# RG-LRU channels taken as skewed pairs of generators between the mLSTM pieces of a Hymba-style trunk

## Chip, cores and metric

One Trainium2 chip, 8 cores, all running the same program (core i works on batch entry i mod 4, so every batch entry is computed twice). The metric is the device time in microseconds of the slowest core. Lower is better.

## What is computed

Two layers over a sequence of 4096 positions with 1024 features. Each layer normalises, projects into five pieces, mixes them in two groups (RG-LRU, a gated linear recurrence per channel, and a chunked mLSTM with 4 heads), and projects back:

```python
for l in range(DEPTH):                      # DEPTH = 2
    h = rms_norm(x, norm_g[l]) * (1 + scale) + shift
    rg_x, rg_z, ml_x, ml_o, ml_z = split(h @ w_in[l])
    y_rg = rglru(conv(rg_x)) * silu(rg_z)
    y_ml = mlstm_branch(ml_x, ml_o) * silu(ml_z)
    x = x + gate * (concat(y_rg, y_ml) @ w_out[l])
# rglru: r = sigmoid(x@w_a + b_a); i = sigmoid(x@w_x + b_x)
#        log_a = -8 * r * softplus(-lam); a = exp(log_a)
#        u = sqrt(1 - exp(2*log_a)) * (i * x);  h_t = a_t*h_(t-1) + u_t
# mlstm: per head and chunk of 128: scores q k^T with decay weights, plus the
#        carried 256x256 state C; then C = decay*C + (weighted k)^T v
```

## The kernel before

Features lie on partitions: a layer's activations are 8 chunks of 128 partitions x 256 positions (T = 256). The sequence is walked in 16 tiles of 256 positions, and each tile goes through the two layers, so there are 32 steps that run one after the other with the same instructions. Every weight is streamed from memory in each step, in pieces of 2048 KB (bf16 in SBUF) through a ring of three slots: pieces 0 to 4 are the five parts of w_in, 5 the small weights, 6 and 7 the halves of w_out. The order of loads is 0, 1, 2, 5, 3, 4, 6, 7; `release` frees a slot and issues the next load from the POOL queue, which waits there until the last matmul that read the slot is done.

A step has three stages. First the norm, the projections of pieces 0, 1, 2, the mLSTM convolution and the q, k, v products. Then the stage that the change touches, called here the mixed stage: it begins after the small gate instructions (`dec`, L566) and ends where the square `sq` of all of `cell` (L775) starts on ScalarE. Last the mLSTM output norm and the projection with w_out (L776 to L812).

Three kinds of work are interleaved in the mixed stage by the order in which the program emits it. Each engine executes its own instructions in just this order, and waits on semaphores of the others:

- **RG-LRU**, in ten parts that I call S1 to S10: S1 builds four diagonal matrices for a channel chunk (two on ScalarE, two on VectorE, L498); S2 convolves with them on TensorE and ScalarE writes `bX`; S3 casts to `xcb` (VectorE), does two matmuls a chunk and an Exp of each on ScalarE (`bR`, `bI`); S4 is their Ln and S5 their Exp; S6 the Exps into `bA` and `bM` and a product into `bI`; S7 the Ln and S8 the Exp of `bM`; S9 the product of `bI` and `bM` and the recurrence (`tensor_tensor_scan`, L756); S10 stores the carried state `rgh` (ScalarE) and writes `yT` (VectorE). Before, each part is done for four chunks (`NB = 4` buffers) at once and the eight chunks are two batches, L703 to L763. S4 with S5 and S7 with S8 are one part each there, so that a batch has 7 gaps.
- **mLSTM**, 8 items (2 chunks of 128 positions x 4 heads), each in four pieces. A1 (L578): score and k, v matmuls into `psS`, `psVK`; for items 0 and 4 also `ml_prep` (L570), an f32 matmul of 512 columns and its Exp `eb`. A2 (L595): `wT`, `vx` (ScalarE), `qs` and `nbc` (POOL), `kw`, `pT` (VectorE, `kw` after `vx`). B1 (L609): all matmuls into `psND` and `psC`. B2 (L630): `rec` as an Abs on ScalarE, then on VectorE the update of `C`, a max, a small update, the reciprocal, the cast to `Cb`, and `cell`. `psND` is one bank, so B1 of an item waits for `cell` of the item before it. The list `ml_sched` (L650) is A1(0), A2(0), then for i from 1 to 7: A1(i), B1(i-1), A2(i), B2(i-1), then B1(7), B2(7): 32 pieces. `ml_emit(n)` emits the next n.
- **Fills**, F0 to F7 (`fill_pair`, L670): each does two chunks of the projections with pieces 3 and 4, 16 matmuls of 256 columns, and then on ScalarE two Exps from PSUM, two Lns and two Exps; from F4 on VectorE also writes `zsm` twice. F3 is followed by `release` of piece 3 (load of piece 6), F7 by that of piece 4 (load of piece 7), the end of the stage by that of piece 5 (load of piece 0 of the next step).

General matmul results share three PSUM banks in turn (`gen_bank`, L254). `per_gap` (L702) is 3: after every part of a batch, three pieces of mLSTM and one fill are emitted, until both are used up.

Of the kernel before, what the change touches and what calls it, by code (L numbers as in the profile page):

```python
# [9 lines left out]
ALU = mybir.AluOpType  # L10
AF = mybir.ActivationFunctionType
# [98 lines left out]
def build_nc(nt=NT, nl=NL, dbg=None):  # L110
# [18 lines left out]
    with contextlib.ExitStack() as es:  # L129
# [39 lines left out]
        NB = 4  # L169
        bX = SB("bX", [128, NB, T], F32)  # L170
        bR = SB("bR", [128, NB, T], F32)
        bI = SB("bI", [128, NB, T], F32)
        bA = SB("bA", [128, NB, T], F32)
        bM = SB("bM", [128, NB, T], F32)
        bX_b = [Buf("bX%d" % i) for i in range(NB)]
        bR_b = [Buf("bR%d" % i) for i in range(NB)]
        bI_b = [Buf("bI%d" % i) for i in range(NB)]
        bA_b = [Buf("bA%d" % i) for i in range(NB)]
        bM_b = [Buf("bM%d" % i) for i in range(NB)]
# [79 lines left out]
        def ACT(out, in_, func, reads, writes, bias=None, scale=None):  # L259
            kw_ = {}  # L260
            if bias is not None:
                kw_["bias"] = bias
            if scale is not None:
                kw_["scale"] = scale
            return fw.op("act", lambda e: e.activation(out=out, in_=in_, func=func, **kw_), reads, writes)  # L265

        def TT(eng, out, in0, in1, op, reads, writes):
            return fw.op(eng, lambda e: e.tensor_tensor(out=out, in0=in0, in1=in1, op=op), reads, writes)  # L268
# [145 lines left out]
        try:  # L414
# [4 lines left out]
          for sidx, (ti, l) in enumerate(steps):  # L419
# [94 lines left out]
              for bt in range(2):  # L514
                  cs = [bt * NB + ci for ci in range(NB)]
# [5 lines left out]
                  for hf in range(2):  # L521
                      sl = slice(2 * hf, 2 * hf + 2)
                      ACT(bX[:, sl, :], bR[:, sl, :], AF.Exp, bR_b[sl], bX_b[sl], scale=-1.0)
                  for hf in range(2):
                      sl = slice(2 * hf, 2 * hf + 2)
                      ACT(bX[:, sl, :], bX[:, sl, :], AF.Ln, bX_b[sl], bX_b[sl], bias=1.0)
                  for hf in range(2):
                      sl = slice(2 * hf, 2 * hf + 2)
                      ACT(bX[:, sl, :], bX[:, sl, :], AF.Exp, bX_b[sl], bX_b[sl], scale=-1.0)
                  for hf in range(2):  # L530
                      sl = slice(2 * hf, 2 * hf + 2)
# [117 lines left out]
              ml_sched = []  # L649
# [11 lines left out]
              def ml_emit(n):  # L661
                  for _ in range(n):
                      if ml_pos[0] < len(ml_sched):
                          f_, a_ = ml_sched[ml_pos[0]]
                          f_(a_)
                          ml_pos[0] += 1
# [3 lines left out]
              def fill_pair():  # L670
                  k = fill_pos[0]
                  if k >= 8:
                      return
                  fill_pos[0] += 1
                  piece = 3 if k < 4 else 4
                  c0 = (k % 4) * 2
                  banks = []
                  for c in (c0, c0 + 1):
                      banks.append(win_chunk(piece, c))
                  outs = []  # L680
                  for ii, c in enumerate((c0, c0 + 1)):
                      pb, pbb = banks[ii]
                      if piece == 3:
                          o_, ob_ = sgo[:, c, :], sgo_b[c]
                      else:
                          o_, ob_ = tmp[ii][1][:], tmp_b[ii][1]
                      outs.append((o_, ob_))
                      ACT(o_, pb[:, 0:T], AF.Exp, [pbb], [ob_], scale=-1.0)
                  for (o_, ob_) in outs:
                      ACT(o_, o_, AF.Ln, [ob_], [ob_], bias=1.0)  # L690
                  for (o_, ob_) in outs:
                      ACT(o_, o_, AF.Exp, [ob_], [ob_], scale=-1.0)
                  if piece == 4:
                      for ii, c in enumerate((c0, c0 + 1)):
                          pb, pbb = banks[ii]
                          TT("dve", zsm[:, c, :], pb[:, 0:T], outs[ii][0], ALU.mult, [pbb, outs[ii][1]], [zsm_b[c]])
                  if k == 3:
                      release(sidx, 3)
                  if k == 7:
                      release(sidx, 4)  # L700

              per_gap = max(1, (len(ml_sched) + 13) // 14)  # L702
              for bt in range(2):  # L703
                  cs = [bt * NB + ci for ci in range(NB)]
                  for ci, c in enumerate(cs):
                      diag_build(ci, c, O_RCW)
                  ml_emit(per_gap)
                  fill_pair()
                  for ci, c in enumerate(cs):
                      pb, pbb = conv_mm(ci, c, rgx, rgx_b)  # L710
                      ACT(bX[:, ci, :], pb[:, 0:T], AF.Identity, [pbb, par_b], [bX_b[ci]], bias=pcol(l, O_RCB)[:, c:c + 1])
                  ml_emit(per_gap)
                  fill_pair()
                  for ci, c in enumerate(cs):
                      CP("dve", xcb[:, ci, :], bX[:, ci, :], [bX_b[ci]], [xcb_b[ci]])
                  gb = []
                  for ci, c in enumerate(cs):
                      pr, prb = gen_bank()
                      MM(pr[:, 0:T], w_a3[:, c, :], xcb[:, ci, :], True, True, [swb, xcb_b[ci]], [prb])
                      ACT(bR[:, ci, :], pr[:, 0:T], AF.Exp, [prb, par_b], [bR_b[ci]], scale=-1.0, bias=dv[:, l, c:c + 1])  # L720
                      pi_, pib = gen_bank()
                      MM(pi_[:, 0:T], w_x3[:, c, :], xcb[:, ci, :], True, True, [swb, xcb_b[ci]], [pib])
                      ACT(bI[:, ci, :], pi_[:, 0:T], AF.Exp, [pib, par_b], [bI_b[ci]], scale=-1.0, bias=dv[:, l, 8 + c:9 + c])
                  ml_emit(per_gap)
                  fill_pair()
                  for hf in range(2):
                      sl = slice(2 * hf, 2 * hf + 2)
                      ACT(bR[:, sl, :], bR[:, sl, :], AF.Ln, bR_b[sl], bR_b[sl], bias=1.0)
                      ACT(bI[:, sl, :], bI[:, sl, :], AF.Ln, bI_b[sl], bI_b[sl], bias=1.0)
                  for hf in range(2):  # L730
                      sl = slice(2 * hf, 2 * hf + 2)
                      ACT(bR[:, sl, :], bR[:, sl, :], AF.Exp, bR_b[sl], bR_b[sl], scale=-1.0)
                      ACT(bI[:, sl, :], bI[:, sl, :], AF.Exp, bI_b[sl], bI_b[sl], scale=-1.0)
                  ml_emit(per_gap)
                  fill_pair()
                  for ci, c in enumerate(cs):
                      ACT(bA[:, ci, :], bR[:, ci, :], AF.Exp, [bR_b[ci], par_b], [bA_b[ci]], scale=dv[:, l, 24 + c:25 + c])
                      ACT(bM[:, ci, :], bR[:, ci, :], AF.Exp, [bR_b[ci], par_b], [bM_b[ci]], scale=dv[:, l, 32 + c:33 + c])
                  for hf in range(2):
                      sl = slice(2 * hf, 2 * hf + 2)  # L740
                      TT("dve", bI[:, sl, :], bI[:, sl, :], bX[:, sl, :], ALU.mult, bI_b[sl] + bX_b[sl], bI_b[sl])
                  ml_emit(per_gap)
                  fill_pair()
                  for hf in range(2):
                      sl = slice(2 * hf, 2 * hf + 2)
                      ACT(bM[:, sl, :], bM[:, sl, :], AF.Ln, bM_b[sl], bM_b[sl], scale=-1.0, bias=1.0)
                  for hf in range(2):
                      sl = slice(2 * hf, 2 * hf + 2)
                      ACT(bM[:, sl, :], bM[:, sl, :], AF.Exp, bM_b[sl], bM_b[sl], scale=0.5)
                  ml_emit(per_gap)  # L750
                  fill_pair()
                  for hf in range(2):
                      sl = slice(2 * hf, 2 * hf + 2)
                      TT("dve", bI[:, sl, :], bI[:, sl, :], bM[:, sl, :], ALU.mult, bI_b[sl] + bM_b[sl], bI_b[sl])
                  for ci, c in enumerate(cs):
                      fw.op("dve", lambda e: e.tensor_tensor_scan(out=bM[:, ci, :], data0=bA[:, ci, :], data1=bI[:, ci, :],  # L756
                                                                  initial=rgh[l][:, c:c + 1], op0=ALU.mult, op1=ALU.add),
                            [bA_b[ci], bI_b[ci], rgh_b[l][c]], [bM_b[ci]])
                  ml_emit(per_gap)
                  fill_pair()  # L760
                  for ci, c in enumerate(cs):
                      CP("act", rgh[l][:, c:c + 1], bM[:, ci, T - 1:T], [bM_b[ci]], [rgh_b[l][c]])
                      TT("dve", yT[:, c, :], bM[:, ci, :], zsr[:, c, :], ALU.mult, [bM_b[ci], zsr_b[c]], [yT_b[c]])  # L763
              ml_emit(len(ml_sched))
              while fill_pos[0] < 8:
                  fill_pair()
# [9 lines left out]
              for h in range(4):  # L776
# [8 lines left out]
                  for dc in range(2):  # L785
                      c = 2 * h + dc
# [106 lines left out]
```

How the kernel before makes its waits and increments, by code:

```python
    def _wait(self, e, key, val):  # L48
        if self.seen[e].get(key, 0) >= val:
            return
        self.eng[e].wait_ge(self.sems[key], val)
        self.seen[e][key] = val
# [16 lines left out]
    def op(self, e, ins_fn, reads=(), writes=(), signal=True):  # L69
        xr = [b for b in reads if b.excl]
        if xr:
            reads = [b for b in reads if not b.excl]
            writes = list(writes) + xr
        self.deps(e, reads, writes)
        ins = ins_fn(self.eng[e])
        n = self.cnt[e] + 1
        if signal:
            ins.then_inc(self.sems[e], 1)
            self.cnt[e] = n
        for b in writes:
            b.lw = (e, n)
            b.rd = {}
        for b in reads:
            if b.rd.get(e, 0) < n:
                b.rd[e] = n
        return ins
# [1 line left out]
    def dma(self, q, key, out, in_, reads=(), writes=()):  # L88
        if key not in self.sems:
            self.sems[key] = self.nc.alloc_semaphore("d_" + key)
            self.cnt[key] = 0
        self.deps(q, reads, writes)
        ins = self.eng[q].dma_start(out=out, in_=in_)
        v = self.cnt[key] + 16
        ins.then_inc(self.sems[key], 16)
        self.cnt[key] = v
        for b in writes:
            b.lw = (key, v)
            b.rd = {}
        for b in reads:
            if not b.norec:
                b.rd[key] = v
        return ins
```

## Time and profile before

| | us |
|---|---|
| median of 2 runs | 6546.89 (6543.22 to 6550.57) |
| profiled execution, slowest core | 6510.97, span 6509.9 |
| spans of the 8 cores | 6455.6 to 6509.9 |
| TensorE busy in the span | 3881.3 |
| ScalarE busy | 3212.2 |
| VectorE busy | 2708.6 |
| GpSimd busy | 1173.1 |

The chain of work that ended last is 40% TensorE, 19% issue, 18% ScalarE, 14% VectorE, 8% DMA. No engine is near full use. The mean granted TensorE clock is 0.759 of full speed on this core. The 32 steps look alike, so that one step is read in detail: the one whose mixed stage runs from 3044.2 to 3141.2 us.

### The profile page before, as it was taken

What the parts mean: (1) busy time and instruction counts of PE and PEld (TensorE: products, weight loads), DVE (VectorE), ACT (ScalarE), POOL (GpSimd) and SP (SyncE); (2) the same over time, 40 slices, a digit from 0 to 9 for tenths busy, and PEclk for the clock granted to TensorE, in tenths of its full rate; (3) what the DMA queues carried; (4) which work ended last, traced back from release to release, by engine and by line L of the source; (5) the groups of instructions that cost most, each with busy time, mean ns of one, the idle gap of its engine ahead of it and who ended that gap; (6) DMA issues with size and microseconds to landing.
All of it is one profiled execution on the core that took longest, in us unless ns stands there. A gap on an engine that the chain in (4) does not pass through costs nothing.

```text
span 6509.9 us, 93200 instructions; the slowest of 8 cores (6455.6 to 6509.9 us)
## 1 busy us (share of the span) xinstructions
PE 3881.3 (60%) x26496; PEld 2706.9 (42%) x26496; DVE 2708.6 (42%) x6899; ACT 3212.2 (49%) x8678; POOL 1173.1 (18%) x1876
## 2 busy tenths in 40 slices
PE   8655655656556565565656556555565655566565
PEld 8543443434334343344434344343343433444343
DVE  0334443444434344443444434444443444434444
ACT  0454554545455454554544555454544545545454
POOL 0121211112121111221111212121211211212121
PEclk9877777777677777777777777777777777777777
DMA  4666456674465663565664556663656645656743
GB/s 164 90 92 108 73 79 95 93 113 77 76 101 86 104 104 66 91 99 93 95 100 73 89 93 99 108 88 69 104 85 98 104 85 76 100 92 92 117 73 64
DMA packets 549729, 603.41 MB, mean 93 GB/s; under 512 B 176240, under 2 KB 307568, under 8 KB 549232
## 3 DMA queue, kind: packets, MB, share of 16 engines
q0 software_dynamic: 502784, 538.49, 54.3%
q1 hardware_dynamic: 46448, 58.95, 3.2%
q8 instruction: 231, 3.78, 0.2%
q14 instruction: 266, 2.18, 0.1%
HBM read 1119.06 MB, written 16.78 MB: 174 GB/s over the span
## 4 chain that ended last, share of the span: by engine, by line
PE 40%; issue 19%; ACT 18%; DVE 14%; DMA 8%; ACTq 1%; DVEq 0%; POOL 0%; SPq 0%; POOLq 0%
PE psg L287 30%; DMA ring<-w_in 5%; ACT tmp L265 4%; PE psM L287 4%; PE psND L287 3%; DMA xT_sb<-xT 3%; ACT bM L265 2%; ACT bX L265 2%; ACT dg L265 2%; DVE tmp L276 2%; DVE C L276 2%; ACT bR L265 1%; DVE yT L268 1%; DVE cell L268 1%; ACT sq L265 1%
## 5 line engine op out<-in xcount | busy, mean ns | idle before, releaser
L287 PE MATMUL psg<-hb,ring 128*128 128x256 bf16 x10240 | 1538.3, 311 | 240.4 <-ACT hb L265 119.2
L287 PEld LDWEIGHTS psg<-hb,ring 128*128 128x128 bf16 x10240 | 1125.5, 112 | 628.9 <-issue 376.2
L287 PE MATMUL psg<-yT,ring 128*128 128x256 bf16 x4096 | 604.4, 305 | 114.8 <-DVE yT L268 110.2
L287 PEld LDWEIGHTS psg<-yT,ring 128*128 128x128 bf16 x4096 | 442.2, 109 | 259.4 <-issue 171.9
L287 PE MATMUL psND<-pT,vx 128*128 128x128 bf16 x512 | 138.2, 277 | 644.9 <-DVE cell L268 640.8
L265 ACT ACTIVATE tmp<-psg 128x256 f32<-128x256 f32 x640 | 236.7, 376 | 573.3 <-PE psg L287 557.7
L265 ACT ACTIVATE tmp<-tmp 128x256 f32<-128x256 f32 x1152 | 436.6, 414 | 109.7 <-DVE yT L268 55.5
L272 DVE TENSOR_SCALAR kw<-psVK,wst 128x256 bf16<-128x256 f32 x256 | 123.3, 481 | 802.8 <-ACT vx L280 789.9
L93 POOL DMA_DIRECT2D ring<-w_in x160 | 148.1, 926 | 1691.0 <-DMA xT_sb<-xT 899.9
L265 ACT ACTIVATE sq<-xT_sb 128x256 bf16<-128x256 f32 x256 | 96.0, 410 | 626.5 <-DMA xT_sb<-xT 361.2
L268 DVE TENSOR_TENSOR zsr<-psg,tmp 128x256 f32<-128x256 f32 x256 | 108.7, 424 | 591.6 <-ACT tmp L265 591.6
L287 PEld LDWEIGHTS psND<-pT,vx 128*128 128x128 bf16 x512 | 62.4, 122 | 686.1 <-issue 683.4
L272 DVE TENSOR_SCALAR dg<-ident,pv_sb 128x128 bf16<-128x128 bf16 x1024 | 205.8, 253 | 317.7 <-ACT dg L265 314.8
L93 POOL DMA_DIRECT2D ring<-w_out x64 | 61.0, 953 | 1491.3 <-PE psg L287 1491.3
L287 PE MATMUL psg<-mlx,dg 128*128 128x256 bf16 x1024 | 190.7, 349 | 219.2 <-DVE dg L272 152.9
L265 ACT ACTIVATE sgo<-psg 128x256 f32<-128x256 f32 x256 | 98.3, 384 | 451.9 <-PE psg L287 451.9
L265 ACT ACTIVATE dg<-ident,pv_sb 128x128 bf16<-128x128 bf16 x1024 | 311.9, 389 | 0.0
L287 PE MATMUL psg<-mxc,ring 128*128 128x256 bf16 x1024 | 219.6, 381 | 108.7 <-ACT qkv L280 80.3
L287 PE MATMUL psM<-sq,inv 128*128 128x256 bf16 x384 | 114.7, 318 | 283.2 <-ACT sq L265 282.7
L287 PE MATMUL psg<-sq,inv 128*128 128x256 bf16 x256 | 59.7, 413 | 363.7 <-ACT sq L265 363.7
L268 POOL TENSOR_TENSOR qs<-qkv,eb 128x256 bf16<-128x256 bf16 x256 | 176.3, 689 | 475.9 <-PE psND L287 272.4
L265 ACT ACTIVATE sq<-cell 128x256 bf16<-128x256 f32 (+1 forms) x160 | 114.4, 715 | 276.9 <-DVE cell L276 267.4
(127 smaller groups left out, 8275.5 us busy)
## 6 DMA issues: line engine op xcount, KB each, us to landing
ring<-w_in POOLq DMA_DIRECT2D x160, 2048.0 KB, 19.9
ring<-w_out POOLq DMA_DIRECT2D x64, 2048.0 KB, 14.2
ring<-w_ada SPq DMA_DIRECT2D x12, 2048.0 KB, 9.3
xT_sb<-xT SPq DMA_DIRECT2D x32, 512.0 KB, 5.8
ring<-ml_w_q POOLq DMA_DIRECT2D x128, 128.0 KB, 10.2
ring<-ml_w_k POOLq DMA_DIRECT2D x128, 128.0 KB, 10.2
ring<-ml_w_v POOLq DMA_DIRECT2D x128, 128.0 KB, 10.2
oT<-cell SPq DMA_DIRECT2D x16, 1024.0 KB, 6.8
```

The source lines that it names most:

```text
L93: ins = self.eng[q].dma_start(out=out, in_=in_)
L265: return fw.op("act", lambda e: e.activation(out=out, in_=in_, func=func, **kw_), reads, writes)
L268: return fw.op(eng, lambda e: e.tensor_tensor(out=out, in0=in0, in1=in1, op=op), reads, writes)
L272: return fw.op(eng, lambda e: e.tensor_scalar(out=out, in0=in0, scalar1=s1, scalar2=None, op0=op0), reads, writes)
L276: return fw.op("dve", lambda e: e.scalar_tensor_tensor(out=out, in0=in0, scalar=scalar, in1=in1, op0=op0, op1=op1), reads, writes)
L287: return fw.op("pe", lambda e: e.matmul(out, lhsT=lhsT, rhs=rhs, start=start, stop=stop), reads, writes, signal=signal)
```

## The change

The two batches of four chunks become four generators of two chunks (`rg_gen2(k)`, chunks 2k and 2k+1, in the two halves of the same four buffers). A generator has ten parts, S1 to S10 (S4, S5, S7 and S8 are parts of their own). A scheduler advances at most two generators in turn; the second starts when the first has done four parts. After every part of a generator one piece of mLSTM is emitted (before: three after a part of four chunks), and after every fourth part one fill. The instructions, their shapes and their number are the same; only the order of emission differs.

```diff
-              per_gap = max(1, (len(ml_sched) + 13) // 14)
-              for bt in range(2):
-                  cs = [bt * NB + ci for ci in range(NB)]
-                  for ci, c in enumerate(cs):
+              def rg_gen2(k):
+                  h_ = k % 2
+                  sl = slice(2 * h_, 2 * h_ + 2)
+                  prs = [(2 * h_, 2 * k), (2 * h_ + 1, 2 * k + 1)]
+                  for ci, c in prs:
                       diag_build(ci, c, O_RCW)
-                  ml_emit(per_gap)
-                  fill_pair()
+                  yield
...
+                  ACT(bR[:, sl, :], bR[:, sl, :], AF.Ln, bR_b[sl], bR_b[sl], bias=1.0)
+                  ACT(bI[:, sl, :], bI[:, sl, :], AF.Ln, bI_b[sl], bI_b[sl], bias=1.0)
+                  yield
+                  ACT(bR[:, sl, :], bR[:, sl, :], AF.Exp, bR_b[sl], bR_b[sl], scale=-1.0)
+                  ACT(bI[:, sl, :], bI[:, sl, :], AF.Exp, bI_b[sl], bI_b[sl], scale=-1.0)
+                  yield
...
+                  yield
+                  for ci, c in prs:
                       CP("act", rgh[l][:, c:c + 1], bM[:, ci, T - 1:T], [bM_b[ci]], [rgh_b[l][c]])
                       TT("dve", yT[:, c, :], bM[:, ci, :], zsr[:, c, :], ALU.mult, [bM_b[ci], zsr_b[c]], [yT_b[c]])
+
+              SKEW = 4
+              pending = list(range(4))
+              active = []
+              adv = 0
+              while pending or active:
+                  if pending and len(active) < 2 and (not active or active[0][1] >= SKEW):
+                      active.append([rg_gen2(pending.pop(0)), 0])
+                  for ent in list(active):
+                      try:
+                          next(ent[0])
+                          ent[1] += 1
+                      except StopIteration:
+                          active.remove(ent)
+                      ml_emit(1)
+                      adv += 1
+                      if adv % 4 == 0:
+                          fill_pair()
               ml_emit(len(ml_sched))
               while fill_pos[0] < 8:
                   fill_pair()
```

## Rows read from the trace of the kernel before

**Rows 1.** Stretches: start:end, length, busy us (and instructions) per engine, granted clock, DMA
```profile
254.00:352.60 98.60, 50.80 (x332) 34.71 (x331) 50.26 (x127) 54.72 (x157) 19.10 (x31) 0.71 0.38 65
3044.20:3141.20 97.00, 49.61 (x332) 34.19 (x332) 50.20 (x127) 54.72 (x157) 19.08 (x31) 0.73 0.40 65
6378.80:6474.20 95.40, 49.73 (x332) 34.20 (x332) 49.49 (x127) 54.73 (x157) 18.30 (x30) 0.73 0.25 45
```

**Rows 2.** Waits, whole span: who waited for whom, us in total, times, longest
```profile
PE psND L287 <- DVE cell L268: 640.8, 127, 8.0
```

**Rows 3.** Timeline of TensorE in one mixed stage: start, duration, instruction, idle before it
```profile
3053.89 0.22 PE L287 MATMUL psND<-pT,vx 128*128 128x128 bf16 x1
...
3054.67 1.91 PE L287 MATMUL psg<-hb,ring 128*128 128x256 bf16 x16
...
3062.09 0.31 PE L287 MATMUL psND<-pT,vx 128*128 128x128 bf16 x1
...
3074.15 0.27 PE L287 MATMUL psND<-pT,vx 128*128 128x128 bf16 x1 [7.61 <-DVE cell L268]
...
3096.54 0.27 PE L287 MATMUL psND<-pT,vx 128*128 128x128 bf16 x1 [1.75 <-DVE cell L268]
...
3097.95 3.62 PE L287 MATMUL psg<-hb,ring 128*128 128x256 bf16 x16
...
3109.09 0.27 PE L287 MATMUL psND<-pT,vx 128*128 128x128 bf16 x1 [6.39 <-DVE cell L268]
```

**Rows 4.** Timeline of ScalarE in the same stage
```profile
3046.52 0.58 ACT L265 ACTIVATE eb<-psg 128x512 f32<-128x512 f32 x1
...
3052.85 1.77 ACT L265 ACTIVATE bX<-psg,pv_sb 128x256 f32<-128x256 f32 x4
...
3056.95 1.32 ACT L265 ACTIVATE sgo<-sgo 128x256 f32<-128x256 f32 x4
3058.95 0.47 ACT L265 ACTIVATE bR<-psg,dv 128x256 f32<-128x256 f32 x1 [0.68 <-PE psg L287]
...
3061.46 0.52 ACT L265 ACTIVATE bI<-psg,dv 128x256 f32<-128x256 f32 x1
...
3067.60 0.62 ACT L265 ACTIVATE bR<-bR 128x512 f32<-128x512 f32 x1
...
3071.75 0.26 ACT L265 ACTIVATE rec<-psND 128x128 f32<-128x128 f32 x1
...
3080.42 0.50 ACT L265 ACTIVATE bA<-bR,dv 128x256 f32<-128x256 f32 x1
...
3083.61 0.35 ACT L280 CAST vx<-psVK 128x256 bf16<-128x256 f32 x1
...
3103.17 0.46 ACT L280 COPY rgh<-bM 128x1 f32<-128x1 f32 x4
3103.53 2.44 ACT L265 ACTIVATE dg<-ident,pv_sb 128x128 bf16<-128x128 bf16 x8
```

**Rows 5.** Timeline of VectorE in the same stage
```profile
3058.05 0.89 DVE L281 CAST xcb<-bX 128x256 bf16<-128x256 f32 x4
...
3096.97 1.28 DVE L268 TENSOR_TENSOR bI<-bI,bM 128x512 f32<-128x512 f32 x2
3098.18 2.67 DVE L756 TENSOR_TENSOR_SCAN bM<-bA,rgh,bI 128x256 f32<-128x256 f32 x4
...
3103.07 0.76 DVE L268 TENSOR_TENSOR zsm<-psg,tmp 128x256 f32<-128x256 f32 x2 [1.38 <-ACT tmp L265]
...
3106.41 0.74 DVE L276 SCALAR_TENSOR_TENSOR C<-C,dec,psC 128x512 f32<-128x512 f32 x1
...
3117.85 0.48 DVE L272 TENSOR_SCALAR kw<-psVK,wst 128x256 bf16<-128x256 f32 x1 [1.71 <-ACT vx L280]
```

**Rows 6.** The chain that ended last, after that stage: start, us, what
```profile
3152.51 3.79 PE psg L287 x17
...
3169.24 25.56 DMA ring<-w_in
```

More of the change, by code:

```diff
@@ L700, in fill_pair @@
                       release(sidx, 4)
-              per_gap = max(1, (len(ml_sched) + 13) // 14)
-              for bt in range(2):
-                  cs = [bt * NB + ci for ci in range(NB)]
-                  for ci, c in enumerate(cs):
+              def rg_gen2(k):
[3 more added lines that the diff above has]
+                  for ci, c in prs:
                       diag_build(ci, c, O_RCW)
-                  ml_emit(per_gap)
-                  fill_pair()
-                  for ci, c in enumerate(cs):
+                  yield
+                  for ci, c in prs:
                       pb, pbb = conv_mm(ci, c, rgx, rgx_b)
                       ACT(bX[:, ci, :], pb[:, 0:T], AF.Identity, [pbb, par_b], [bX_b[ci]], bias=pcol(l, O_RCB)[:, c:c + 1])
-                  ml_emit(per_gap)
-                  fill_pair()
-                  for ci, c in enumerate(cs):
+                  yield
+                  for ci, c in prs:
                       CP("dve", xcb[:, ci, :], bX[:, ci, :], [bX_b[ci]], [xcb_b[ci]])
-                  gb = []
-                  for ci, c in enumerate(cs):
+                  for ci, c in prs:
                       pr, prb = gen_bank()
@@ L723, in build_nc @@
                       ACT(bI[:, ci, :], pi_[:, 0:T], AF.Exp, [pib, par_b], [bI_b[ci]], scale=-1.0, bias=dv[:, l, 8 + c:9 + c])
[L724 to L733, printed above, removed]
@@ L734, in build_nc @@
-                  ml_emit(per_gap)
-                  fill_pair()
-                  for ci, c in enumerate(cs):
+                  yield
[4 more added lines that the diff above has]
+                  ACT(bI[:, sl, :], bI[:, sl, :], AF.Exp, bI_b[sl], bI_b[sl], scale=-1.0)
@@ L737, in build_nc @@
+                  yield
+                  for ci, c in prs:
                       ACT(bA[:, ci, :], bR[:, ci, :], AF.Exp, [bR_b[ci], par_b], [bA_b[ci]], scale=dv[:, l, 24 + c:25 + c])
                       ACT(bM[:, ci, :], bR[:, ci, :], AF.Exp, [bR_b[ci], par_b], [bM_b[ci]], scale=dv[:, l, 32 + c:33 + c])
-                  for hf in range(2):
-                      sl = slice(2 * hf, 2 * hf + 2)
-                      TT("dve", bI[:, sl, :], bI[:, sl, :], bX[:, sl, :], ALU.mult, bI_b[sl] + bX_b[sl], bI_b[sl])
@@ L742, in build_nc @@
[L742 to L755, printed above, removed]
+                  TT("dve", bI[:, sl, :], bI[:, sl, :], bX[:, sl, :], ALU.mult, bI_b[sl] + bX_b[sl], bI_b[sl])
+                  yield
+                  ACT(bM[:, sl, :], bM[:, sl, :], AF.Ln, bM_b[sl], bM_b[sl], scale=-1.0, bias=1.0)
+                  yield
@@ L756, in build_nc @@
+                  ACT(bM[:, sl, :], bM[:, sl, :], AF.Exp, bM_b[sl], bM_b[sl], scale=0.5)
+                  yield
+                  TT("dve", bI[:, sl, :], bI[:, sl, :], bM[:, sl, :], ALU.mult, bI_b[sl] + bM_b[sl], bI_b[sl])
+                  for ci, c in prs:
                       fw.op("dve", lambda e: e.tensor_tensor_scan(out=bM[:, ci, :], data0=bA[:, ci, :], data1=bI[:, ci, :],
@@ L758, in build_nc @@
                             [bA_b[ci], bI_b[ci], rgh_b[l][c]], [bM_b[ci]])
-                  ml_emit(per_gap)
-                  fill_pair()
-                  for ci, c in enumerate(cs):
+                  yield
+                  for ci, c in prs:
                       CP("act", rgh[l][:, c:c + 1], bM[:, ci, T - 1:T], [bM_b[ci]], [rgh_b[l][c]])
                       TT("dve", yT[:, c, :], bM[:, ci, :], zsr[:, c, :], ALU.mult, [bM_b[ci], zsr_b[c]], [yT_b[c]])
+              SKEW = 4
[15 more added lines that the diff above has]
+                          fill_pair()
               ml_emit(len(ml_sched))
```

## Prediction, made before the changed kernel was run

> **What bounds the kernel now.** I read the page first: no engine is busy for more than 60% of the span, and the chain that ended last changes hands all the time. So the kernel is bound by the order in which engines wait for one another, and that has to be read in the stage that is changed. The second view is busy time by stretch. A mixed stage takes 98.6, 97.0 and 95.4 us in the first, the fifteenth and the last of the 32 steps [rows 1], half of a step. In its 97 us ScalarE works 54.7, VectorE 50.2 and TensorE 49.6: nobody is full. The third view, the waits, names the largest one inside the stage: TensorE stands before B1 until `cell` of the item before is written, 640.8 us in 127 waits [rows 2]. The fourth, the timelines of the three engines side by side, shows how one such round runs.
>
> From B1's first matmul: B1, then the 16 matmuls of the fill, then ScalarE's six instructions of the fill, which can't end before TensorE has ended. I call this the trip, and take it from B1's start to the next instruction of ScalarE. It took 4.4 us from B1(0) at 3053.89 to the end of the `sgo` group at 3058.27, 5.5 from B1(1) at 3062.09 to 3067.60, 6.3 from B1(2) at 3074.15 to 3080.42, and 6.6 from B1(4) at 3096.54 to 3103.17 [rows 3, 4]. The work is the same; the clock isn't: the fill of 3054.67 took 1.91 us, at 2.4 GHz, that of 3097.95 took 3.62, at 1.2, and the stage's mean is 0.73 of full [rows 1, 3]. The two long trips began behind idle time of TensorE (7.61 and 1.75 us, the latter the second wait in a row). After the trip come the RG-LRU instructions that stand in ScalarE's queue, then `rec`, then VectorE up to `cell`: 2.1 us from the end of `rec` (3072.01) to B1(2), or 2.7 us from the start of the `C` update (3106.41) to B1(5) if VectorE is late [rows 3 to 5].
>
> **The change.** It removes, adds and resizes no instruction; DMAs and their queue keep their order among themselves. All of the effect is in who stands behind whom. I number the parts of the four generators g0 to g3 as the scheduler emits them. Piece 4i+4 is B1(i) for i up to 6, and fill Fi is emitted right behind it. Then follow, each behind one part: A2(i+1), B2(i), A1(i+2), B1(i+1). So in the new order every B2(i) stands behind its own fill and two parts, seven times in seven. Before, B2 came in the same gap as its B1, ahead of the fill's ScalarE work, for items 0, 3, 6 and 7, and only the other four had a fill and a part of four chunks between. The parts are half as long now; the fill isn't.
>
> Prices per part of two chunks, from groups that took [rows 4, 5]: `dg` 2.44 for eight, so S1 1.2; `bX` 1.77 for four, S2 0.9; gate Exps from 3058.95 to 3061.46 for seven intervals, 0.36 each, S3 1.45; `bR`/`bI` from 3067.60 to 3071.75 for eight, 0.52 each, S4 and S5 1.04, S7 and S8 0.52; `bA`/`bM` from 3080.42 to 3083.61 for eight, S6 1.6; `rgh` 0.2; `vx` 0.35, `rec` 0.3. On VectorE a product 0.6, a scan 0.67, `zsm` 0.8 for two. From the cast to `xcb` (3058.05) to the first gate Exp (3058.95) 0.9. `kw` is 0.48 and starts when `vx` ends; with `pT` I take 0.7.
>
> Loop i is B1(i) to B1(i+1): a trip and what stands behind it.
> Loops 0 and 5 (S5, S1): S5 1.04, `vx` 0.35, then VectorE does `kw` and `pT`, waits for ScalarE's second pair of diagonals and builds its own until 1.8 us after `vx`, and needs the 2.7 us: 5.9 each. Loop 3 has S7 instead of S5: 5.4.
> Loops 1 and 6 (S7, S3): 0.52 + 0.35 + 0.7 + 0.9 + 1.45 + 0.3 + 2.1 = 6.3 each.
> Loop 2 (S9, S5): `vx` 0.35, S5 and `rec` 1.35, 2.1: 3.8.
> Loop 4 (S9, S3) is the bad one: VectorE has `zsm` 0.8, the product 0.6 and two scans 1.3 ahead of `wT`, `kw`, `pT` 1.0, then 0.9 + 1.45 + 0.3 + 2.1: 8.4.
> Sum 42.0. What stands after `rec` (S6, S2 and so on, at most 2.5 us) is hidden under VectorE's 2.1 and the next trip.
> The trips: the first follows steady matmul work, 4.4. The other six begin cold, but each has a convolution, gates or A1 a little ahead of it, as the trip of 5.5 had; I take 5.9, between 5.5 and 6.3. That is 39.8.
> Ahead of B1(0): `eb` ends at 3047.1, 2.9 into the stage; then two `bX` 0.9, `vx` 0.35, 0.7, 0.9, 1.45 and A1(1) with its matmuls, estimated 0.7: 7.9. Now B1(0) is at 9.7.
> Behind B1(7), from its start: trip 5.9, `zsm` 0.8, S9 of g2 1.9, `rgh` 0.3 (it waits for the scans and holds up what is behind it), S6 of g3 1.6, S7 and S8 with a drain each 1.2, S9 with its hand-over 2.0, `rgh` 0.2: 13.9. In the profile this end takes 10.9.
> Stage: 7.9 + 39.8 + 42.0 + 13.9 = 103.6 us, against 97.0: +6.6 a step, 32 times, +211. The profiled execution took 6511, so 6722; the runs shown have a median of 6547, 36 more, so on their scale 6758. The rest of a step I cost at nothing: it starts from `sq` as before, and its loads are issued in the same order.
>
> Two edits I price at zero, with cover. Release of piece 3 makes POOL wait for F3 before `qs(4)` and `nbc(4)`: they are ready some 7 us into a loop of 11, cover 4; without it each microsecond costs 32. GpSimd's eight products of `cell` and `sgo` follow release 4: they end before `sq`, which stands behind the last `rgh`.
>
> **A rule against the trace.** The trips show that the clock is half of what decides: 4.4 warm, 6.6 cold [rows 3, 4]. The Trainium skill, TensorE: Matmul & The Clock Gate, section "Why this matters for your kernels", asks to avoid idle gaps between bursts of matmuls so that the clock isn't lowered again; the trace agrees, the long trips being behind idle time. Smaller parts would shorten single gaps and give warm trips by that rule; by my walk TensorE still stands idle three to four us behind each fill and then only gets a few matmuls. The same page's specification table says that ScalarE and VectorE work strictly in order, which speaks against this change and agrees with `rec` at 3071.75 standing behind eight RG-LRU instructions.
>
> **Rivals.**
> *Clock kept high.* All trips 4.4, tail 12.4: 7.9 + 30.8 + 42.0 + 12.4 = 93.1, -3.9 a step, 6547 - 125 = 6422. For it: no gap as long as 7.61 us [rows 3]. Against it: after idle or thin stretches the old fills ran slowly. It is this that decides between signs: over 2% slower (101.1 a stage) as long as the seven later trips average above 5.5, within 2% from there down to 4.4, and faster below, or if VectorE's part is 0.3 us cheaper in each loop as well.
> *Clock always low.* Trips 6.6: 108.5, +11.5, or 6915.
> *The load of w_out becomes late.* Its second half is now issued about 9 us before the stage's end and is needed 11.3 us after it (3152.51 against 3141.2) [rows 6]. A load alone in its queue is hidden; one that takes 25.56 us beside a second, as at 3169.24, would be 5.4 late, +173: 6931. The earlier of two loads should land first, so I give it little.
> *The change does nothing*: the walk overprices the loops by the 6.6 us, about 0.9 each. Then 6547.
>
> **How the numbers follow.** Two per cent, 131 us, is about what a measurement of this kernel can tell from no change. Forecast (stage 101 to 107) 0.44; clock always low 0.11; late load 0.05; within 2%, by warm trips in part or an overpriced walk, 0.26; faster by over 2%, warm trips and a cheaper VectorE chain, 0.14. So faster 0.14, same 0.26, slower 0.60. The range 6480 to 6900 leaves out the faster case with a little beside it, and most of the late load; the forecast's own range is 6675 to 6870.
>
> **What would show it.** In the profile after: seven B1 starts spaced about 10 to 14 us, the longest from B1(4) to B1(5); before each, TensorE idle for `cell`, so that this wait stays above 640 us in total; ScalarE's `rec` behind fill and parts; B1(0) at about 8 us, the tail 13 to 14. I am wrong if B1s come closer than 10 us, which means fills at 1.9 us or a `rec` that is not behind them, or if the stages outside change.

## The result and the profile after

The changed kernel takes 6944.88 us (median of 11 runs), the kernel before 6546.89: 1.061 times as long, 95% interval 1.057 to 1.066. Slower was right, the size was not: 6758 had been forecast, and the range ended at 6900. In some executions one die or both show a lower granted clock and a longer time; ratios compare only the others.

The time is lost in the mixed stage, as expected. Each row below is one mixed stage (start:end, length, then busy us of TensorE, weight loads, VectorE, ScalarE and GpSimd, the granted clock and the DMA share), the fourteenth and the fifteenth of the 32:

```profile
3028.60:3141.76 113.16, 57.69 (x332) 38.52 (x332) 53.99 (x128) 55.57 (x157) 18.16 (x31) 0.64 0.24 41
3254.30:3361.30 107.00, 55.55 (x332) 37.46 (x332) 51.86 (x128) 55.57 (x156) 20.10 (x31) 0.64 0.20 33
```

ScalarE and GpSimd work as long as before, TensorE longer because of the lower clock (0.64 against 0.73 in [rows 1]). The mean over the 32 stages, from `dec` to the start of `sq` in the timelines, is 109.5 us against 97.1 before: 12.4 more, 397 us in all, of the 461 us by which the two profiled spans differ. The stage before it takes 65.2 against 63.4 us, but the slowest core is another one: core 1 has 63.4 in both kernels. The output stage takes 28.2 against 28.0. So the change acts in the mixed stage alone.

Where B1 of each item starts on TensorE in the first of these two stages (start, duration, instruction, idle before it):

```profile
3037.77 0.31 PE L287 MATMUL psND<-pT,vx 128*128 128x128 bf16 x1
...
3049.54 0.27 PE L287 MATMUL psND<-pT,vx 128*128 128x128 bf16 x1 [0.43 <-DVE cell L268]
...
3056.97 0.66 PE L287 MATMUL psg<-xcb,ring 128*128 128x256 bf16 x3 [3.72 <-DVE xcb L281]
...
3061.22 0.27 PE L287 MATMUL psND<-pT,vx 128*128 128x128 bf16 x1 [2.37 <-DVE cell L268]
...
3062.63 3.27 PE L287 MATMUL psg<-hb,ring 128*128 128x256 bf16 x16
...
3071.25 0.26 PE L287 MATMUL psND<-pT,vx 128*128 128x128 bf16 x1 [1.23 <-DVE cell L268]
...
3082.97 0.22 PE L287 MATMUL psND<-pT,vx 128*128 128x128 bf16 x1 [0.43 <-DVE cell L268]
...
3095.70 0.27 PE L287 MATMUL psND<-pT,vx 128*128 128x128 bf16 x1 [1.82 <-DVE cell L268]
...
3107.86 0.26 PE L287 MATMUL psND<-pT,vx 128*128 128x128 bf16 x1 [0.79 <-DVE cell L268]
...
3120.96 0.26 PE L287 MATMUL psND<-pT,vx 128*128 128x128 bf16 x1 [2.89 <-DVE cell L268]
```

What these rows show is seven nearly equal loops of 10 to 13 us. Before, the same distances were 8.2, 12.1, 14.8, 7.6, 12.6, 15.0 and 6.2 [rows 3 for five of the starts]. ScalarE in the loop from 3061.22 shows what a loop is made of:

```profile
3064.64 0.38 ACT L265 ACTIVATE sgo<-psg 128x256 f32<-128x256 f32 x1 [4.01 <-PE psg L287]
3066.00 0.38 ACT L265 ACTIVATE sgo<-psg 128x256 f32<-128x256 f32 x1 [0.97 <-PE psg L287]
3066.28 1.32 ACT L265 ACTIVATE sgo<-sgo 128x256 f32<-128x256 f32 x4
3067.50 0.36 ACT L280 CAST vx<-psVK 128x256 bf16<-128x256 f32 x1
3067.75 0.64 ACT L265 ACTIVATE bR<-bR 128x512 f32<-128x512 f32 x1
3068.28 0.62 ACT L265 ACTIVATE bI<-bI 128x512 f32<-128x512 f32 x1
3068.80 0.27 ACT L265 ACTIVATE rec<-psND 128x128 f32<-128x128 f32 x1
```

`rec` needs only B1, which had ended about 1.4 us after 3061.22, and starts at 3068.80: it stood six microseconds behind the fill, `vx` and S5 in ScalarE's queue. The next B1 follows 2.2 us after its end. ScalarE waits 4 us for the fill's matmuls with this `rec` behind them in its queue.

The end of the same stage holds what I had not foreseen. VectorE, then ScalarE, then GpSimd:

```profile
3127.57 0.76 DVE L268 TENSOR_TENSOR zsm<-psg,tmp 128x256 f32<-128x256 f32 x2 [2.25 <-ACT tmp L265]
3128.25 5.56 DVE L268 TENSOR_TENSOR bI<-bI,bM 128x512 f32<-128x512 f32 x1
3133.91 1.67 DVE L740 TENSOR_TENSOR_SCAN bM<-bA,rgh,bI 128x256 f32<-128x256 f32 x2
```

```profile
3135.02 0.19 ACT L280 COPY rgh<-bM 128x1 f32<-128x1 f32 x1 [6.21 <-DVE bM L740]
```

```profile
3126.63 0.94 POOL L93 DMA_DIRECT2D ring<-w_out  x1 [28.60 <-PE psg L287]
3127.56 0.88 POOL L93 DMA_DIRECT2D ring<-w_in  x1
3128.45 5.93 POOL L268 TENSOR_TENSOR cell<-cell,sgo 128x256 f32<-128x256 f32 x8
```

A product that takes 0.7 us elsewhere takes 5.56, nearly as long as GpSimd's eight products of `cell` and `sgo`, which run without a break beside it. They run together because GpSimd had stood at the load of w_out, which waits for fill 7. ScalarE's `rgh`, and S6 to S8 behind it, wait for that.

### The profile page after: what moved, and what is told of

It reads as the page before. It is cut to its first block, busy times and chain, and to the rows that moved or that the text cites. A ratio compares the mean times of both kernels' runs of the same rounds, so it can differ in the third digit from the quotient of the medians.

```text
span 6970.8 us, 93105 instructions; the slowest of 8 cores (6860.1 to 6970.8 us)
## 1 busy us (share of the span) xinstructions
PE 4131.6 (59%) x26496; PEld 2844.5 (41%) x26496; DVE 2786.5 (40%) x6899; ACT 3233.7 (46%) x8678; POOL 1173.7 (17%) x1876
## 4 chain that ended last, share of the span: by engine, by line
PE 41%; ACT 16%; DVE 16%; issue 14%; DMA 10%; POOL 1%; DVEq 0%; ACTq 0%; SPq 0%; POOLq 0%
PE psg L287 31%; DMA ring<-w_in 6%; PE psND L287 4%; PE psM L287 4%; ACT tmp L265 3%; DMA xT_sb<-xT 3%; DVE bI L268 2%; DVE bM L740 2%; ACT bM L265 2%; ACT dg L265 2%; DMA ring<-ml_w_if 2%; DVE tmp L276 2%; ACT bR L265 2%; PE psC L287 2%; ACT sgo L265 1%
## 5 line engine op out<-in xcount | busy, mean ns | idle before, releaser
L287 PE MATMUL psg<-hb,ring 128*128 128x256 bf16 x10240 | 1639.0, 327 | 230.9 <-ACT hb L265 120.0
L287 PEld LDWEIGHTS psg<-hb,ring 128*128 128x128 bf16 x10240 | 1183.7, 117 | 666.4 <-issue 359.5
L287 PE MATMUL psg<-yT,ring 128*128 128x256 bf16 x4096 | 624.1, 312 | 100.3 <-DVE yT L268 92.3
L287 PE MATMUL psg<-xcb,ring 128*128 128x256 bf16 x512 | 138.2, 355 | 531.0 <-DVE xcb L281 489.2
L287 PE MATMUL psS<-qkv 128*128 128x128 bf16 x512 | 94.6, 282 | 423.9 <-DVE pT L268 423.9
L268 DVE TENSOR_TENSOR zsm<-psg,tmp 128x256 f32<-128x256 f32 x256 | 97.3, 420 | 541.6 <-ACT tmp L265 540.8
L287 PEld LDWEIGHTS psg<-xcb,ring 128*128 128x128 bf16 x512 | 49.6, 106 | 624.5 <-issue 612.1
```

The costliest lines, as they stand in the source:

```text
L287: return fw.op("pe", lambda e: e.matmul(out, lhsT=lhsT, rhs=rhs, start=start, stop=stop), reads, writes, signal=signal)
```

## The experiments

The kernel before was run beside each. Ratios are against it, with 95% intervals. The stage is the mean over the 32 mixed stages of the slowest core, and the last column is the granted TensorE clock in them, as a share of full speed: where two kernels ran at different clocks, a difference of a microsecond or two in the stage can't be put down to their order alone.

| run | ratio | stage us | clock |
|---|---|---|---|
| the kernel before | 1 | 97.1 | 0.72 |
| the change | 1.061 (1.057 to 1.066) | 109.5 | 0.66 |
| fill behind B2 | 0.932 (0.926 to 0.937) | 82.7 | 0.73 |
| fill behind A2 | 1.015 (1.001 to 1.029) | 100.9 | 0.66 |
| skew off | 1.076 (1.058 to 1.095) | 112.7 | 0.64 |
| extra matmuls | 1.018 (1.012 to 1.023) | 100.6 | 0.89 |
| products first | 1.047 (1.041 to 1.054) | 105.9 | 0.68 |
| no GpSimd products | 1.053 (1.048 to 1.057) | 106.0 | 0.66 |
| fill behind B2, products first | 0.928 (0.917 to 0.939) | 81.4 | 0.67 |
| the same again | 0.929 (0.925 to 0.933) | 81.2 | 0.70 |
| before, four per gap | 1.129 (1.117 to 1.140) | 121.5 | 0.65 |
| before, fill behind B2 | 0.919 (0.905 to 0.933) | 79.9 | 0.68 |
| before, fill behind B2, products first | 0.922 (0.919 to 0.926) | 80.1 | 0.75 |
| the same with extra matmuls | 0.913 (0.908 to 0.918) | 78.3 (cores 0 to 3) | 0.82 |
| before, products first | 1.007 (1.003 to 1.010) | 96.4 | 0.68 |

**Is it the place of the fill?** My theory: every `rec` stands behind its own item's fill. One number is changed, nothing else:

```diff
-                      if adv % 4 == 0:
+                      if adv % 4 == 2:
                           fill_pair()
```

> The changed kernel with each fill emitted two parts later in the round of four, right behind B2 of an item instead of right behind its B1 (adv % 4 == 2). Nothing else changes. Order theory (the loss comes from rec standing behind the fill of its own item and two parts in all seven loops): the fill's matmuls and ScalarE work then lie under VectorE's 2.1 us up to cell and under B1, loops fall from about 11.7 us to 8 to 9 us, the mixed stage from 109.5 to 82 to 92 us, the kernel to 6100 to 6400 us. Clock theory (the loss is the lower clock, whatever the order): trips keep their length, stage within 3 us of 109.5, 6850 to 7050 us. Grain theory (parts of two chunks are dearer than parts of four): no change either.

6106.73 us, 0.932: the stage fell by 26.8 us, more than the change had cost. ScalarE and TensorE in this run:

```profile
3252.61 0.28 ACT L265 ACTIVATE rec<-psND 128x128 f32<-128x128 f32 x1
3254.10 0.38 ACT L265 ACTIVATE sgo<-psg 128x256 f32<-128x256 f32 x1 [1.21 <-PE psg L287]
3255.80 0.38 ACT L265 ACTIVATE sgo<-psg 128x256 f32<-128x256 f32 x1 [1.32 <-PE psg L287]
```

```profile
3252.13 3.57 PE L287 MATMUL psg<-hb,ring 128*128 128x256 bf16 x16
...
3256.57 0.31 PE L287 MATMUL psND<-pT,vx 128*128 128x128 bf16 x1
```

Now `rec` goes ahead of the fill, and VectorE's 2 us lie under the fill's matmuls: B1 at 3256.57 has no wait for `cell`. The seven loops have means of 7.0 to 9.2 us. The clock theory is out as the main cause: it foresaw a stage within 3 us of 109.5. So is the grain theory: the parts are as small as in the change.

**Is every later place better, or is it this one step?** One part later than in the change, with B2 still behind the fill:

```diff
-                      if adv % 4 == 0:
+                      if adv % 4 == 1:
```

> The changed kernel with each fill emitted one part later than in the change (adv % 4 == 1), behind A2 and still in front of B2, one part short of the run with adv % 4 == 2. Order theory: rec still stands behind the fill, only vx has come in front of it, so VectorE's kw and pT run under the fill; the stage falls by the vx, kw and pT share only, to 100 to 108 us, kernel 6650 to 6900 us. A gradual rival (any later place is better, the gain grows evenly with the shift): half of the gain of the two-part shift, stage near 96, kernel near 6520 us.

The stage is 100.9 us. One part's shift gives 8.6 us and the second, the one that passes B2, 18.2. The step over B2 is the large one: the seven loops sum to 82.1 us in the change, 75.8 here and 56.7 with the fill behind B2, and the rest of the differences lies ahead of B1(0) and behind B1(7). The gain of the first is near the upper edge of what I had allowed, and the gradual rival, a stage near 96, is out.

**The same misplacement without pairs.** The kernel before, in batches of four chunks, with the fills put behind B1 as in the change:

```diff
-              per_gap = max(1, (len(ml_sched) + 13) // 14)
+              per_gap = 4
```

> The kernel before with per_gap = 4 instead of 3: still two batches of four chunks, but now each fill stands right behind B1 of an item and B2 behind the fill and a whole part, as in the changed kernel. Order theory: the alignment alone costs; seven loops of trip 5.9, a part of four chunks 2 to 4, vx, rec and VectorE 2.7 to 4.5, about 13 each, then six gaps with RG-LRU alone; stage 105 to 118 us, kernel 6800 to 7200 us. Grain theory (the loss of the change comes from the small parts): within 2% of the kernel before.

7394.87 us, 1.129, stage 121.5: worse than the upper end of what was foreseen by 3.5 us. The loops sum to 90.6, as expected; its end, with six gaps of RG-LRU alone, is 25.5 us long. The loops have means of 10.4 to 14.2. ScalarE in one of them:

```profile
2777.82 0.38 ACT L265 ACTIVATE sgo<-psg 128x256 f32<-128x256 f32 x1 [6.41 <-PE psg L287]
...
2784.36 0.35 ACT L280 CAST vx<-psVK 128x256 bf16<-128x256 f32 x1
2784.61 0.27 ACT L265 ACTIVATE rec<-psND 128x128 f32<-128x128 f32 x1
```

Its B1 was at 2774.62, ten us before `rec`. So the place of the fill costs without any pair or skew. With this place the pairs are better than the fours (109.5 against 121.5): their loops sum to 8.5 us less, as a shorter part stands in front of `rec`, and their end is 6.8 us shorter.

**And the right place without pairs.** The same, shifted by two pieces:

```diff
-              per_gap = max(1, (len(ml_sched) + 13) // 14)
+              per_gap = 4
+              ml_emit(2)
```

> The kernel before, two batches of four chunks, with two pieces of mLSTM emitted ahead of the first batch and then four in each gap (per_gap = 4), so that each fill stands right behind B2. It is the run with four per gap with the pieces shifted by two. Order theory: the shift alone takes the stage from 121.5 us to 90 to 100, about the kernel before or up to 5% below it; the parts of four chunks still stand whole in front of rec, so it stays above the 82.7 us of the pairs. Grain theory in its strong form (the pairs give all of the gain once the order is right): within 2% of the kernel before or slower. If it comes to 6110 us, the pairs and the skew are worth nothing and only the order counts.

6040.47 us, 0.919, stage 79.9. I had expected 90 to 100, counting the part of four chunks as standing in front of `rec`. But it stands in front of B1 too. Where B1 needs nothing of it, TensorE goes ahead with B1 and the fill while ScalarE is still at the part. TensorE, then ScalarE:

```profile
3216.48 0.24 PE L287 MATMUL psND<-pT,vx 128*128 128x128 bf16 x1
...
3217.38 2.27 PE L287 MATMUL psg<-hb,ring 128*128 128x256 bf16 x16
```

```profile
3216.54 0.62 ACT L265 ACTIVATE bR<-bR 128x512 f32<-128x512 f32 x1
...
3220.18 0.62 ACT L265 ACTIVATE bI<-bI 128x512 f32<-128x512 f32 x1
...
3221.43 0.28 ACT L265 ACTIVATE rec<-psND 128x128 f32<-128x128 f32 x1
3221.60 0.66 ACT L265 ACTIVATE sgo<-psg 128x256 f32<-128x256 f32 x2
```

The part runs under the fill, the fill's results are ready when `rec` is done, and the loops have means of 4.9 to 9.2 us. From 121.5 to 79.9 by two pieces of shift, with batches, parts and instructions as in the kernel before.

**Does the skew matter?**

```diff
-              SKEW = 4
+              SKEW = 10
```

> The changed kernel with SKEW = 10: the four generators run one after the other, never two at once; mLSTM pieces and fills keep their places in the count of parts. Order theory (fill in front of rec decides, not the skew): loops of about the same length, the end a little longer because all parts from S3 of the last generator stand behind B1(7); stage 106 to 115 us, kernel within 3% of the changed one. Rival (the skew itself is the gain or the loss): more than 5% away from 6945 us.

Stage 112.7 against 109.5, at a clock of 0.64 against 0.66. On cores 4 to 7, at 0.67, it is 111.5: there the loops have the same sum as in the change (82.2 against 82.1) and the end takes 20.8 instead of 18.7. So the skew is worth about 2 us a stage, at the end. The ratios, 1.076 and 1.061, have intervals that overlap. The skew was tried only with the fill in the wrong place.

**The clock.** The changed kernel with matmuls that nobody uses (`warm(48)` behind the fill's matmuls, `warm(16)` ahead of B1):

```diff
+              def warm(n):
+                  for _ in range(n):
+                      MM(psM[:, 384:512], ones_b[:], inv1024[:], True, True, [const_b], [], signal=False)
```

> The changed kernel with extra matmuls of 128 columns into unused columns of psM: 48 behind each fill's matmuls, 16 ahead of each B1. They compute nothing that is used and are there to keep TensorE busy where it stands idle. Clock theory: granted clock in the stage above 0.9, trips about 4.4 us instead of 5.5 to 6.6, stage 98 to 103 us, kernel 6600 to 6750 us. Order theory with a small part for the clock: the same trips, since both take the trip from the clock; but the seven waits of rec behind fill and parts stay, so that the stage doesn't come below 97. If the extra matmuls last longer than the idle time, the stage grows: above 110 us.

```profile
2495.90:2599.60 103.70, 70.50 (x844) 60.23 (x844) 54.09 (x128) 55.22 (x156) 18.17 (x31) 0.88 0.26 47
3522.00:3621.00 99.00, 70.21 (x844) 60.48 (x843) 51.94 (x129) 55.22 (x156) 20.16 (x31) 0.90 0.24 36
```

512 more matmuls in a stage, and it is 8.9 us shorter. The granted clock is 0.88 to 0.90 instead of 0.64, not quite the 0.9 and more that was foreseen, and F1 to F6 took 1.9 us in nearly all stages. The loops sum to 72.3 us instead of 82.1, while B1(0) comes 1.6 us later. So the low clock is worth about 9 of the 109.5, and somewhat more than that if the extra matmuls cost anything. But even so the stage is longer than that of the kernel before, which ran at 0.72: the order costs by itself.

**The long product at the end.** The loads moved behind the products, so that GpSimd does these as the cells come:

```diff
-                  if k == 7:
-                      release(sidx, 4)
...
-              release(sidx, 5)
...
                   TT("pool", cell[:, c, :], cell[:, c, :], sgo[:, c, :], ALU.mult, [cell_b[c], sgo_b[c]], [cell_b[c]])
+              release(sidx, 4)
+              release(sidx, 5)
```

> The changed kernel with the releases of pieces 4 and 5 emitted behind the eight GpSimd products of cell and sgo instead of ahead of them, so that GpSimd isn't held by the load that waits for fill 7 and does the products as the cells are written. Port theory (eight products at once in 5.9 us keep VectorE's product of 5.56 us waiting): the stretch from B1(7) to sq falls from 18.5 us to about 13.9, as I had predicted it, the stage to about 105, the kernel to 6780 to 6820 us. Rival (the long product of VectorE has another cause, such as the fill's data or a semaphore): tail stays at 18 us, 6930 us. Rival (the products are then spread over other VectorE work and cost there what they give here): B1(7) comes later by some 3 us, 6900 us.

The end of the stage fell from 18.7 to 15.2 us, the kernel to 6856.14: somewhat less of a gain than the 13.9 us and the 6780 to 6820 foreseen. GpSimd now works two by two, at 3681.85 and 3686.33, and is done when VectorE comes to its product:

```profile
3681.85 1.41 POOL L268 TENSOR_TENSOR cell<-cell,sgo 128x256 f32<-128x256 f32 x2 [9.37 <-DVE cell L268]
3686.33 1.41 POOL L268 TENSOR_TENSOR cell<-cell,sgo 128x256 f32<-128x256 f32 x2 [3.07 <-DVE cell L268]
```

```profile
3688.33 0.68 DVE L268 TENSOR_TENSOR bI<-bI,bM 128x512 f32<-128x512 f32 x1
```

That run moved two loads as well. To part the two, the products were left out and the loads kept in place:

> The changed kernel without the eight GpSimd products of cell and sgo; they are left out, so that the output gate of the mLSTM group is missing. The releases and loads stay where the change has them. Port theory: VectorE's product of bI and bM takes 0.7 us in every stage instead of 5.56 in about half of them, the scans 1.4, the stretch from B1(7) to sq falls from 18.7 to 14.5 to 15.5 us, as with the products first (15.2), the stage to 105 to 106 us, kernel 6830 to 6870 us. Rival (the order of the releases and loads, which the run with the products first also moved, makes the difference): the tail stays at 17 us or more, kernel 6900 us or more.

The end takes 14.8 us, the stage 106.0, the kernel 6867.98 us. The 128 instructions of VectorE that form this product, with minimum, median and maximum in ns; first in the changed kernel, then without the products:

```profile
L268 DVE TENSOR_TENSOR bI<-bI,bM x128: 679/684/6233, 278.1 to 6931.6; 128x512 f32<-128x512 f32 x128
```

```profile
L268 DVE TENSOR_TENSOR bI<-bI,bM x128: 679/681/693, 282.9 to 6822.8; 128x512 f32<-128x512 f32 x128
```

It is the products, not the loads.

**Both edits, and what the pairs are worth.**

> The changed kernel with both edits: each fill right behind B2 (as the run with adv % 4 == 2) and the releases of pieces 4 and 5 behind the eight GpSimd products. With the first edit alone the stage was 82.7 us and VectorE's max (rec) still took 2.48 us, a scan pair 2.09, while six products ran. Port theory: these fall to about 0.2 and 1.4, stage 79 to 81.5 us, kernel 6020 to 6070 us against 6107 with the first edit alone. Rival (products spread over the loops cost elsewhere): stage within 1 us of 82.7.

> The kernel before with the fills behind B2 (two pieces ahead, then four per gap) and with the releases of pieces 4 and 5 behind the eight GpSimd products. Fill 7 stands there six gaps before the end, so that GpSimd isn't held at the end and few products pile up: Port theory gives less than in the changed kernel, stage 78.5 to 80 us against 79.9, kernel 0 to 60 us below the run without the second edit. It costs if the load of w_out's second half, now issued only behind the last product, lands after 11 us of the output stage: then the stretch from sq to lnr grows from 28 to 33 us or more and the kernel becomes slower, by 160 us or more.

> The changed kernel with fills behind B2 and the products first, once more, on the same chip as the same two edits in batches of four. Only-the-order theory: within 2% of the fours, 1.5 us of stage either way. If the pairs are worth something of their own they are faster by over 2%.

Pairs with both edits: 0.928 and 0.929, stage 81.4 and 81.2. The second edit takes the end of the stage from 16.8 to 14.6 us; of the whole stage 1.3 to 1.5 us are left, at a lower clock than without it (0.67 and 0.70 against 0.73), at the small end of what was foreseen. The ratio hardly moved from 0.932.

Fours with both edits, run beside the second of these: 0.922, stage 80.1. The pairs are 0.7% behind, with intervals that just overlap, so the two can't be told apart in time: it is within the 2% of the theory that only the order counts. Nor is it a comparison of the order alone. A fast fill took 2.3 us in many stages of the pairs and 1.9 in the fours (clock 0.70 and 0.75), and TensorE waited for the load of w_out, which the second edit issues later, in the pairs and not in the fours:

```profile
PE psg L287 <- DMA ring<-w_out: 103.7, 23, 6.3
```

What can be said is that in no such comparison the pairs come out ahead of the fours once the fills are in the right place, with one edit (82.7 against 79.9) or with both. They get there in another way: the loops of the pairs sum to 57.0 us and their end takes 14.6, those of the fours to 49.5 and 25.4. For the fours the second edit gave nothing (79.9 and 80.1).

> The fours with both edits and 24 extra matmuls of 128 columns behind each fill's matmuls. Clock theory: the fills that took 3.1 to 3.6 us fall to about 2, stage 2 to 4 us shorter, 5900 to 5980 us. Rival: the extra matmuls stand in front of A1 and B1, which now come early, and cost 1.3 us each: stage 5 to 10 us longer.

24 extra matmuls behind each fill gave 0.913, one per cent more. On cores 0 to 3, where the clock was 0.82, the stage is 78.3 us against 79.9 on the same cores without them: a gain of the right sign, a little less than the 2 to 4 us foreseen. The last run is the second edit alone, on the kernel before:

> The kernel before with only the releases of pieces 4 and 5 moved behind the GpSimd products. There the products ran four, two and two, and VectorE's max took 2.0 us once and a product pair 1.8 instead of 1.3: Port theory, gain of 0 to 2 us a stage, kernel 0 to 1% below the kernel before. Rival: w_out's second half, issued some 25 us later than before, is late: slower by 160 us or more.

In the kernel before, the edit on its own gives 1.007: the stage is 0.7 us shorter, the time a little longer. The rival came true in part. The second half of w_out lands 12 us behind the start of `sq`, and the output stage takes 30.3 us instead of 28.0:

```profile
PE psg L287 <- DMA ring<-w_out: 181.1, 26, 8.7
```

The kernel before has no such wait, and the changed kernel has 1.8 us of it.

## Why the prediction was wrong

Stage by stage, in us. The measured values are means over the 32 stages, worked out from the B1 starts in the timelines; a predicted loop is its trip and what stands behind it.

| step of the prediction | predicted | measured |
|---|---|---|
| stage start to B1(0) | 7.9 | 8.7 |
| loop 0 | 10.3 | 11.2 |
| loop 1 | 12.2 | 12.5 |
| loop 2 | 9.7 | 10.2 |
| loop 3 | 11.3 | 11.5 |
| loop 4 | 14.3 | 12.9 |
| loop 5 | 11.8 | 12.0 |
| loop 6 | 12.2 | 11.8 |
| B1(7) to `sq` | 13.9 | 18.7 |
| stage | 103.6 | 109.5 |

**The mechanism held.** B2 behind its own fill seven times in seven: shown by the step over B2, which takes 18 us away, and by the same misplacement in fours. The loops sum to 82.1 us where I had 81.8. That the sum is so close is in part luck, since errors of the trips cancel. The first trip, which I had put at 4.4 behind steady work, took 5.5 in the mean and 6.1 in the stage shown (3037.77 to 3043.84). The next three took 6.0 to 6.5 and not 5.9. The trip of loop 4 took only 4.5, because its fill ran in 1.9 us in most stages, and that of loop 6 took 5.4. Together the first seven are 40.4 us, where I had 39.8. Of the signs, the spacing of the B1 starts, the longest loop and B1(0) came as I had said.

**The step that failed is the end of the stage**, the term "Behind B1(7), 13.9". It was too small by 4.8 us, which over 32 stages is 154 of the some 190 us by which the forecast missed. The cause stands in my own list of edits priced at zero: "GpSimd's eight products of `cell` and `sgo` follow release 4: they end before `sq`". They do. I asked only whether anybody waits for them and not what they do to VectorE while they run. Without them the end takes 14.8, so they are 3.9 of the 4.8; the last microsecond is an error of the walk that no run here explains. The trace of before had the sign: the same max on `rec` that takes 0.22 us is 2.0 where GpSimd's products run beside it, and a product pair takes 1.8 instead of 1.3. VectorE, then GpSimd, before the change:

```profile
3126.47 2.01 DVE L272 TENSOR_SCALAR rec<-rec 128x128 f32<-128x128 f32 x1
...
3134.48 1.82 DVE L268 TENSOR_TENSOR bI<-bI,bX 128x512 f32<-128x512 f32 x2
```

```profile
3126.29 2.78 POOL L268 TENSOR_TENSOR cell<-cell,sgo 128x256 f32<-128x256 f32 x4
...
3134.71 2.17 POOL L268 TENSOR_TENSOR cell<-cell,sgo 128x256 f32<-128x256 f32 x2 [3.01 <-DVE cell L268]
```

The prediction made no use of these rows.

**The range was too narrow on that side.** "Clock always low", 6915, was the nearest case of the clock (with its first trip at 6.6 too, and not at 4.4, it comes to 110.7 us a stage and 6985), but for another reason: the mean of trips 1 to 6 was 5.8 us, not 6.6. The late load didn't come: the output stage keeps its 28 us, and TensorE waits 1.8 us in all for w_out. Release of piece 3, the other edit priced at zero, has no cost that shows: loop 3 took 11.5 us where I had 11.3. "Clock kept high" didn't come by itself; when it was forced it gave 8.9 us and not the 10.5 of my 103.6 to 93.1, on a stage that the extra matmuls also burden.

**One sign was read wrongly.** I had said that TensorE's wait for `cell` would stay above 640 us. It is half of that, and another has taken its place:

```profile
PE psg L287 <- DVE xcb L281: 489.2, 128, 6.0
PE psND L287 <- DVE cell L268: 326.6, 224, 3.1
```

Against [rows 2] there are now 224 short waits instead of 127 long ones, and 489.2 us for `xcb` (128.5 before). The matmuls of the gates, which now stand in between, take over part of TensorE's idle time; the loop around it is as long as I had said. The name of a wait depends on which instruction happens to stand first in the queue. The distance from B1 to B1 was the better sign.

## What to carry to other kernels

When independent work is interleaved into a serial loop, look where the short instruction that carries the loop stands in each in-order queue: it has to go ahead of the long filler of its own round. Here two pieces of shift moved the stage from 121.5 to 79.9 us. Splitting the work finer moved it by 1 to 3 us, and not for the better, once the place was right; the skew was worth about 2 us in the one place where it was tried. A regular interleave repeats its worst place in every round; an irregular one, like the kernel before, only in some. For work costed as hidden, ask also what it does to the engine that runs beside it. And where a load is issued later to free a queue, look whether anybody now waits for it.

## What the runs showed of the hardware

GpSimd and VectorE hinder one another on SBUF operands. One VectorE product of 0.68 us took 4.7 to 6.2 us in 17 of the 32 stages, while eight GpSimd products ran for 5.9 us (5.5 in one). In the other 15 VectorE was slowed in smaller parts (scan pairs 2.09 instead of 1.4) and GpSimd's eight took 7.87 instead of 5.9:

```profile
3351.72 7.87 POOL L268 TENSOR_TENSOR cell<-cell,sgo 128x256 f32<-128x256 f32 x8
```

The Trainium skill, SBUF — State Buffer, section "SBUF: two separate sides", says that the two share a pair of ports as an exclusive lock: whoever starts first has it for a whole instruction, and the other is blocked. The blocking agrees with the trace. If the turn then passed to the one that waits, VectorE should wait for one product of 0.74 us; in 17 stages it waited for about seven, and in 16 of these it ended 0.6 us before the eighth. The section doesn't say who comes next; here it was GpSimd, several times in a row. Nor did an earlier start give VectorE the turn: in 15 of the 17 the profile has its product starting before GpSimd's first.

Which of the two forms a stage takes goes with how much earlier it starts. In the 17 long ones VectorE's product began at most 0.22 us before GpSimd's first, in two of them after it; in 14 of the other 15 it had begun 0.29 us before or earlier. The exception began 0.15 us before. That the start decides is not shown by an experiment. It goes with the layer too: 16 of the 17 are stages of the second layer.

The second surprise is that useless matmuls pay: 512 a stage, at a granted clock of 0.88 to 0.90 instead of 0.64, made it 8.9 us shorter. The longer gaps of TensorE in the changed kernel's mixed stage are 1.5 to 6 us, and most fills took 3.1 to 3.6 us, at or near 1.2 GHz, instead of 1.9 at 2.4.
